# Moving the threshold of an index search from VectorE to GpSimd

## The chip, the cores and the metric

The kernel runs on one core of one Trainium2 chip. The metric is the time of one execution in microseconds (us), read on the device. Engines are called TensorE (PE in rows; its loads of the stationary operand are PEld), VectorE (DVE), ScalarE (ACT), GpSimd (POOL) and SyncE (SP). They run at the same time, each with its own queue of instructions in order, and meet at semaphores.

## The reference, cut to what matters

The reference is two transformer blocks on 1024 rows of width 1024. The change lies in the sparse attention of the first. For each query row, 8 index heads give a score for each key; keys after the query are set to -1e30; the 256 best keys are kept, and the attention of 8 heads runs over those alone:

```python
dots = einsum('bqhd,bsd->bqhs', iqb, ik) * IDX_DIM ** -0.5
score = einsum('bqh,bqhs->bqs', iwb, relu(dots))
score = where(key_pos[None, :] <= t[:, None], score, NEG_INF)
_, idx = lax.top_k(score, topk)                 # topk = 256
```

Beside it, 8 heads attend in a band of 128 keys (the window). Both results go through one output projection.

## The kernel before, in words

**Tiles and slots.** The 1024 query rows are 8 tiles of 128, taken in `ORDER` = 1, 0, 7, 6, 5, 4, 3, 2; the text numbers them 0 to 7 by their place in this order. Tile 2 looks at 8 x 128 = 1024 keys, tile 3 at 896, and so on to tile 7 at 384; tiles 0 and 1 look at 256 and 128 and need no selection. The stage is written out as a list of slots `(n, i)`: head i of tile n, with n from -1 (a run-in) to 7. Every engine has a loop over the same slots, and the order of its instructions is the order written there.

**A slot on VectorE.** It adds a bias to the logits of one head in PSUM (L2137), takes the row maximum (L2140), adds one index head's scores for tile n+2 (`index_sum`, L2118 and L2121; both inputs in SBUF), does rounds of the selection for tile n+1, takes in the banded logits of tile n+1 from PSUM (`window_scores`, L2087, slots 0 to 3), their maximum (`window_max`, L2095, slot 4) and their sum (`window_sum`, L2104 and L2106, slot 5), and inverts the sum of exponentials of the head (L2152). ScalarE computes the exponentials (L1595, and L1533 for the window), scales (L1587), and empties PSUM; TensorE makes logits (L963), adds the mask (L965), transposes (L975) and multiplies (L984); it makes the index dots (L930) and banded logits (L904) of the coming tiles. `ada_columns` (L937) multiplies a modulation matrix that streams in during tile -1, 0, 1 and 6.

**The selection.** For one tile of 128 rows the 256th best score is found bit by bit: 31 rounds after a first step that settles the sign. A round counts the scores at or above the threshold `limit` (L2038, a pass over all keys with a running sum), compares the count with `need` (L2040), and flips bits of the threshold with an integer exclusive-or (L2043, L2045 for the last). Each of the three waits for the one before. `pick_rounds` hands out the rounds: four in a slot from slot 7 of tile m-2 to slot 6 of tile m-1; for the first selection (tile 2) one or two in a slot, from tile -1 on. After the last round `pick_mask` (L2049 to L2062) makes the mask, which TensorE waits for (`picked`) ahead of the first logits of tile m.

**GpSimd in the stage.** It sets the causal corner of a tile's scores (`causal`, L2739) once all eight index heads are summed, and scales the window's probabilities by the inverted sum in two pieces of four heads (L2749, semaphore `a_r`); TensorE's `window_transposes` waits for them.

## Time and profile before

| what | value |
|---|---|
| median of the runs | 3353.16 us (3352.51 to 3362.8, 3 runs) |
| profiled execution | 3360.41 us, its span 3358.6 us |
| TensorE busy | 3095.0 us, 92% of the span, mean granted clock 0.954 |
| VectorE busy | 1375.4 us, 41% |
| ScalarE busy | 917.0 us, 27% |
| GpSimd busy | 794.3 us, 24% |
| the same, 290 to 741 us | TensorE 371.08, VectorE 399.63, ScalarE 223.05, GpSimd 28.05 of 451 us |

The busy times come from one profiled execution; the share over the span is a mean over stages with different limits. The last line is the attention stage but for its beginning. Matmuls are pipelined, so a busy TensorE need not be at its peak. A granted clock of 1.00 means TensorE's level of 2.4 GHz, 0.5 that of 1.2 GHz, and values between are mixtures.

### The profile page before, as it was taken

To read this page: it belongs to the slowest core of one execution; us is meant where nothing else is said; L and a number is where in the kernel's file an instruction comes from. 1 tells how busy PE (TensorE), PEld (TensorE's weight loads), DVE (VectorE), ACT (ScalarE), POOL (GpSimd) and SP (SyncE) were. 2 spreads that over 40 slices of the span, in tenths; PEclk is the share of its full clock that TensorE was granted. 3 is DMA by queue.
4 is the path that set the end of the run, shared out by engine and by line. 5 is a ranking of instruction groups with operands and counts; after the bars stand their busy time and mean duration, and the time that the engine had idled before them with its cause. 6 is when DMAs were issued, how large, how long until landed. Compare 5 with 4: busy or idle time off the path is not lost. (4 is left out here: it accounts for less than half of the span.)

```text
span 3358.6 us, 38525 instructions
## 1 busy us (share of the span) xinstructions
PE 3095.0 (92%) x15470; PEld 2456.3 (73%) x15470; DVE 1375.4 (41%) x2781; ACT 917.0 (27%) x1571; POOL 794.3 (24%) x322
## 2 busy tenths in 40 slices
PE   5997888788999979999999999999988999999997
PEld 4875455556778768888888847888867788888886
DVE  4038799973323262222222444124554322222226
ACT  3224455553122131111111242023432321211211
POOL 3110000001210143322333442231111232322323
PEclk9997798888999989999999999989989999999999
DMA  5224100031220111111111141100021111111112
GB/s 130 63 67 152 51 1 1 1 96 69 101 69 26 39 47 48 50 50 50 50 50 42 34 149 37 51 29 15 15 107 63 44 51 51 50 50 50 50 43 95
DMA packets 172607, 187.61 MB, mean 56 GB/s; under 512 B 24731, under 2 KB 135195, under 8 KB 172092
## 3 DMA queue, kind: packets, MB, share of 16 engines
q1 hardware_dynamic: 163552, 174.05, 16.6%
q10 hardware_dynamic: 8924, 11.74, 1.1%
q8 instruction: 91, 1.49, 0.2%
q14 instruction: 40, 0.33, 0.0%
HBM read 172.09 MB, written 13.68 MB: 55 GB/s over the span
## 5 line engine op out<-in xcount | busy, mean ns | idle before, releaser
L2707 POOL TENSOR_TENSOR weights_parts<-weights,weights_parts 128x2048 fp32r<-128x2048 f32 (+3 forms) x97 | 437.8, 4513 | 1153.0 <-ACT weights_parts L1401 1153.0
L752 PE MATMUL psum<-x_cols_parts,weights_parts 128*128 128x512 f32 x1552 | 609.0, 392 | 25.0 <-POOL weights_parts L2707 14.8
L754 PE MATMUL psum<-x_cols_parts,weights_parts 128*128 128x512 f32 x1552 | 606.8, 391 | 0.0
L754 PE MATMUL psum<-weights_parts,region_parts 128*128 128x512 f32 x992 | 387.5, 391 | 0.0
L752 PEld LDWEIGHTS psum<-x_cols_parts,weights_parts 128*128 128x128 f32 x1552 | 293.6, 189 | 89.0 <-issue 12.0
L752 PE MATMUL psum<-weights_parts,region_parts 128*128 128x512 f32 x864 | 337.4, 391 | 6.8 <-DVE region_parts L2661 5.8
L754 PEld LDWEIGHTS psum<-x_cols_parts,weights_parts 128*128 128x128 f32 x1552 | 293.5, 189 | 61.6
L753 PE MATMUL psum<-weights_parts,region_parts 128*128 128x512 f32 x864 | 337.1, 390 | 0.0
L1401 ACT ACTIVATE weights_parts<-weights 128x2048 fp32r<-128x2048 f32 (+2 forms) x98 | 181.8, 1855 | 537.7 <-DMA region<-in_bup_h_dram 141.7
L753 PE MATMUL psum<-wide_parts,weights_parts 128*128 128x512 f32 x616 | 241.1, 391 | 0.0
L754 PEld LDWEIGHTS psum<-weights_parts,region_parts 128*128 128x128 f32 x992 | 187.2, 189 | 39.1
L752 PEld LDWEIGHTS psum<-weights_parts,region_parts 128*128 128x128 f32 x864 | 162.8, 188 | 41.5 <-DVE region_parts L2661 6.3
L753 PEld LDWEIGHTS psum<-weights_parts,region_parts 128*128 128x128 f32 x864 | 162.8, 188 | 33.9
L752 PE MATMUL psum<-weights_parts,x_cols_parts 128*128 128x512 f32 (+1 forms) x448 | 171.5, 383 | 8.8 <-DVE wide_parts L2165 3.3
L753 PE MATMUL psum<-extra_parts,weights_parts 128*128 128x512 f32 x456 | 179.6, 394 | 0.0
L2038 DVE TENSOR_SCALAR_CACHE_REDUCE rows<-x_cols,rows 128x1024 bf16<-128x1024 f32 (+5 forms) x186 | 175.0, 941 | 2.9
L753 PE MATMUL psum<-weights_parts,x_cols_parts 128*128 128x512 f32 (+1 forms) x448 | 170.9, 382 | 0.0
L2284 DVE TENSOR_TENSOR x_rows<-x_rows,psum 128x512 f32<-128x512 f32 x112 | 76.9, 687 | 212.2 <-PE psum L754 212.2
L1673 ACT ACTIVATE region<-psum,region 128x512 f32<-128x512 f32 x64 | 44.2, 690 | 387.8 <-PE psum L754 387.8
L1887 ACT ACTIVATE region<-psum 128x512 f32<-128x512 f32 x84 | 50.2, 598 | 360.7 <-PE psum L754 360.7
L2650 DVE TENSOR_SCALAR region<-region 128x1024 f32<-128x1024 f32 x22 | 17.9, 814 | 318.3 <-ACT region L1887 304.9
L2277 DVE CAST region_parts<-region 128x512 fp32r<-128x512 f32 x64 | 27.3, 427 | 287.2 <-POOL region L2771 287.2
(372 smaller groups left out, 5235.7 us busy)
## 6 DMA issues: line engine op xcount, KB each, us to landing
weights<-in_ada_w_dram SPq DMA_DIRECT2D x24, 1024.0 KB, 5.2
weights<-in_ffn_up_w_dram SPq DMA_DIRECT2D x42, 512.0 KB, 4.4
weights<-in_w_up_dram SPq DMA_DIRECT2D x16, 1024.0 KB, 5.0
weights<-in_w_down_dram SPq DMA_DIRECT2D x16, 1024.0 KB, 5.0
weights<-in_m_in_w_dram SPq DMA_DIRECT2D x12, 1024.0 KB, 5.3
weights<-in_ffn_down_w_dram SPq DMA_DIRECT2D x10, 1024.0 KB, 5.0
weights<-in_xa_wkv_dram SPq DMA_DIRECT2D x4, 2048.0 KB, 8.1
weights<-in_m_in_w_dram SPq DMA_DIRECT2D x3, 2048.0 KB, 9.8
```

The costliest lines, as they stand in the source:

```text
L752: pe.matmul(o, lhsT=a_hi, rhs=b_hi, start=(first and i == 0), stop=False)
L753: pe.matmul(o, lhsT=a_hi, rhs=b_lo, start=False, stop=False)
L754: m = pe.matmul(o, lhsT=a_lo, rhs=b_hi, start=False, stop=(last and i == len(terms) - 1))
L1401: act.activation(WHI[buf][:, 0:width], WRAW[buf][:, 0:width], ACT.Copy).then_inc(s("w_hi"), 1)
L1673: act.activation(RU[:, m % 4, :], PS[:, (FT["up"] + m) % 4, :], ACT.Relu, bias=upb[:, m // 4, (m % 4) // 2:(m % 4) // 2 + 1]).then_inc(f_f ...
L1887: act.activation(dst[:, c % 2, BW * (m % 2):BW * (m % 2) + BW], PS[:, n % 4, :], ACT.Copy).then_inc(f_free, 1)
L2038: mark(dve.tensor_scalar(above[:, 0:w], v, limit, None, ALU.is_ge, ALU.add, accum_out=cnt))
L2277: dve.tensor_copy(H_HI[at], RU[:, m % 4, :]).then_inc(s("h_hi"), 1)
L2284: dve.tensor_tensor(v, v, PS[:, 4 + (TT["down"] + m) % 4, :], ALU.add).then_inc(t_free, 1)
L2650: dve.tensor_scalar(dst, src, k[:, 1:2], k[:, 3:4], ALU.mult, ALU.add).then_inc(s("taps"), 1)
L2707: pool.tensor_tensor(WLO[buf][:, 0:width], WRAW[buf][:, 0:width], WHI[buf][:, 0:width], ALU.subtract).then_inc(s("w_lo"), 1)
```

## The change

VectorE keeps the counts, the first step and the mask. The compare and the move of the threshold go to GpSimd (`next_limit`). The threshold is no longer flipped as one 32-bit integer but kept as two 16-bit halves: while the upper 16 bits are searched, GpSimd adds a step to the value of the upper half in float arithmetic and writes it as a 16-bit integer, then the same with the lower half; a float copy of the half (`so_far`) is kept for the next round. Semaphores `pk_count` (VectorE to GpSimd), `pk_limit` (GpSimd to VectorE), `pk_over` and `pk_half` (GpSimd to itself) order them. A round on GpSimd is a compare, a move that waits for it, and a copy that waits for the move; at two bits a memset is added.

VectorE's rounds are spread in a slot: one at its start, one after the row maximum, one after the index sum, the rest at its end; a round but the first waits for the threshold of the round before. A slot that begins with the first step has its rounds after the index sum and at the end. The mask waits for the last move. The window's scaling is cut into four pieces of two heads, placed between the moves of slots 5, 6 and 7; the causal corner follows the last piece.

```diff
--- before.py
+++ after.py
@@ -235,7 +235,8 @@
         equal = ROWf[:, 1536:2048].bitcast(BF16)
         order = ROWf[:, 2336:2848].bitcast(BF16)
         cnt, need, side, begun, edge, limit, over = [ROWf[:, 2848 + i:2849 + i] for i in range(7)]
-        limit_i, over_i = limit.bitcast(I32), over.bitcast(I32)
+        limit_h = limit.bitcast(mybir.dt.uint16)
+        so_far = ROWf[:, 2855:2856]
         QL = view(XTf, 7168, (NH, P))
         WB1f = WB[1][:, :, :].rearrange("p a b -> p (a b)")
         WB0f = WB[0][:, :, :].rearrange("p a b -> p (a b)")
@@ -907,7 +908,7 @@
 
             def window_transposes(m, b):
                 o = shared(("a_t", m, b))
-                pe.wait_ge(s("a_r"), 2 * m + 1 + b // 2)
+                pe.wait_ge(s("a_r"), 4 * m + 1 + b)
                 for j in range(4):
                     if ORDER[m] > 0 or j % 2 == 1:
                         ins = pe.transpose(o[:, j * P:j * P + P], SB[:, 2 * b + j // 2, (j % 2) * P:(j % 2) * P + P], ident[:, :])
@@ -2033,16 +2034,11 @@
                 settled()
                 mark(dve.tensor_scalar(v, v, side, None, ALU.mult))
 
-            def pick_bit(b, w, v):
-
-                mark(dve.tensor_scalar(above[:, 0:w], v, limit, None, ALU.is_ge, ALU.add, accum_out=cnt))
-                settled()
-                mark(dve.tensor_scalar(over_i, cnt, need, float(1 << b), ALU.is_lt, ALU.mult))
-                settled()
-                if b > 0:
-                    mark(dve.scalar_tensor_tensor(limit_i, limit_i, 1 << (b - 1), over_i, ALU.bitwise_xor, ALU.bitwise_xor))
-                else:
-                    mark(dve.tensor_tensor(limit_i, limit_i, over_i, ALU.bitwise_xor))
+            def pick_bit(m, i, w, v):
+
+                if i > 1:
+                    dve.wait_ge(s("pk_limit"), (BITS - 1) * (m - FIRST) + i - 1)
+                dve.tensor_scalar(above[:, 0:w], v, limit, None, ALU.is_ge, ALU.add, accum_out=cnt).then_inc(s("pk_count"), 1)
 
             def pick_mask(m, w, v):
 
@@ -2061,21 +2057,22 @@
                     dve.wait_ge(s("d_l"), NH * (m - 1))
                 dve.tensor_tensor(MSK[:, m % 2, 0:w], above[:, 0:w], equal[:, 0:w], ALU.subtract).then_inc(s("picked"), 1)
 
-            def pick(m, first, last):
+            def pick(m, i):
 
                 w = (ORDER[m] + 1) * P
                 v = score[:, m % 2, 0:w]
-                for i in range(first, last):
-                    if i == 0:
-                        dve.wait_ge(s("ix_c"), m - FIRST + 1)
-                    settled()
-                    if i == 0:
-                        pick_side(m, w, v)
-                    else:
-                        pick_bit(BITS - 1 - i, w, v)
-                    if i == BITS - 1:
-                        settled()
-                        pick_mask(m, w, v)
+                settled()
+                if i == 0:
+                    dve.wait_ge(s("ix_c"), m - FIRST + 1)
+                    pick_side(m, w, v)
+                else:
+                    pick_bit(m, i, w, v)
+
+            def picked_mask(m):
+
+                w = (ORDER[m] + 1) * P
+                dve.wait_ge(s("pk_limit"), (BITS - 1) * (m - FIRST + 1))
+                pick_mask(m, w, score[:, m % 2, 0:w])
 
 
 
@@ -2128,6 +2125,15 @@
             settled()
             for n, i in A_SLOTS:
                 g, m = NH * n + i, n + 1
+                rounds = pick_rounds(n, i)
+                todo = list(range(rounds[1], rounds[3])) if rounds else []
+
+                def next_pick():
+                    if todo:
+                        pick(rounds[0], todo.pop(0))
+
+                if todo and todo[0] > 0:
+                    next_pick()
                 if 0 <= g < NH * NT:
                     b = ORDER[n]
                     L = (b + 1) * P
@@ -2138,22 +2144,24 @@
                 if 0 <= g < NH * NT:
                     dve.wait_ge(s("d_lb"), g + 1)
                     dve.tensor_reduce(nmd[:, i:i + 1], pair, AX.X, ALU.max, negate=True).then_inc(s("d_m"), 1)
+                if todo and todo[0] > 0:
+                    next_pick()
                 if n + 2 > FIRST and picking(n + 2):
                     index_sum(n + 2, i)
+                next_pick()
                 if i == 4 and 0 <= m < NT:
                     window_max(m)
-                rounds = pick_rounds(n, i)
-                if rounds:
-                    pick(rounds[0], rounds[1], rounds[2])
                 if i < 4 and 0 <= m < NT:
                     window_scores(m, i)
                 if 0 <= g < NH * NT:
                     dve.wait_ge(s("d_e"), g + 1)
                     dve.reciprocal(dend[:, i:i + 1], dend[:, i:i + 1]).then_inc(s("d_r"), 1)
-                if rounds:
-                    pick(rounds[0], rounds[2], rounds[3])
                 if i == 5 and 0 <= m < NT:
                     window_sum(m)
+                while todo:
+                    next_pick()
+                if rounds and rounds[3] == BITS:
+                    picked_mask(rounds[0])
                 t = g - NH * (NT - 1) - 2
                 if 0 <= t < NT:
                     if t == 0:
@@ -2739,14 +2747,51 @@
                 pool.affine_select(out=v, in_=v, compare_op=ALU.is_ge, fill=NEG, base=0,
                                    pattern=[[-1, P]], channel_multiplier=1).then_inc(s("ix_c"), 1)
 
+            def next_limit(m, i):
+
+                b, at = BITS - 1 - i, (BITS - 1) * (m - FIRST) + i
+                pool.wait_ge(s("pk_count"), at)
+                half = limit_h[:, 1:2] if b > 15 else limit_h[:, 0:1]
+                c = b % 16
+                pool.tensor_scalar(over, cnt, need, -float(1 << c), ALU.is_lt, ALU.mult).then_inc(s("pk_over"), 1)
+                if b == BITS - 2:
+                    pool.memset(so_far, float(1 << c)).then_inc(s("pk_half"), 1)
+                if b == 16:
+                    pool.memset(limit_h[:, 0:1], float(1 << 15)).then_inc(s("pk_half"), 1)
+                pool.wait_ge(s("pk_over"), at)
+                pool.wait_ge(s("pk_half"), BITS * (m - FIRST) + i + (b <= 16))
+                pool.tensor_scalar(half, over, so_far, float(1 << c >> 1), ALU.add, ALU.add).then_inc(s("pk_limit"), 1)
+                pool.wait_ge(s("pk_limit"), at)
+                if b == 16:
+                    pool.memset(so_far, float(1 << 15)).then_inc(s("pk_half"), 1)
+                elif b > 0:
+                    pool.tensor_copy(so_far, half).then_inc(s("pk_half"), 1)
+
+            def window_scale(m, c):
+                w0, v = P if ORDER[m] == 0 else 0, slice(2 * c, 2 * c + 2)
+                if c == 0:
+                    pool.wait_ge(s("a_d"), m + 1)
+                pool.tensor_tensor(SB[:, v, w0:], SB[:, v, w0:], over_last(den[:, v], 2 * P - w0), ALU.mult).then_inc(s("a_r"), 1)
+
             causal(FIRST)
-            for m in range(NT):
-                if m > FIRST and picking(m):
-                    causal(m)
-                w0 = P if ORDER[m] == 0 else 0
-                pool.wait_ge(s("a_d"), m + 1)
-                for h in (0, 4):
-                    pool.tensor_tensor(SB[:, h:h + 4, w0:], SB[:, h:h + 4, w0:], over_last(den[:, h:h + 4], 2 * P - w0), ALU.mult).then_inc(s("a_r"), 1)
+            for n, i in A_SLOTS:
+                m, rounds = n + 1, pick_rounds(n, i)
+                todo = list(range(max(rounds[1], 1), rounds[3])) if rounds else []
+                scales = {5: (0,), 6: (1, 2), 7: (3,)}.get(i, ()) if 0 <= m < NT else ()
+                if i == 7 and scales:
+                    window_scale(m, 3)
+                if i == 7 and n + 2 > FIRST and picking(n + 2):
+                    causal(n + 2)
+                for j, r in enumerate(todo):
+                    next_limit(rounds[0], r)
+                    if i == 6 and scales and j in (0, 2):
+                        window_scale(m, 1 + j // 2)
+                if i == 6 and scales:
+                    for j in (0, 2):
+                        if j >= len(todo):
+                            window_scale(m, 1 + j // 2)
+                if i == 5 and scales:
+                    window_scale(m, 0)
             low_block(WO0)
             low_block(WO0 + 1)
             low_block(WO0 + 2)
```

## Rows read from the trace of the kernel before

**Rows 1.** Stretches of single tiles: from:to, length, busy (PE to POOL), clock, DMA

```profile
288.50:321.00 32.50, 25.59 (x491) 18.72 (x490) 30.97 (x88) 17.32 (x64) 2.04 (x2) 0.87 0.72 229
...
462.90:544.50 81.60, 68.98 (x353) 44.09 (x354) 74.68 (x184) 41.32 (x84) 4.62 (x3) 0.90 0.00 1
```

**Rows 2.** Waits of VectorE, 371.2 to 741 us: total, times, longest

```profile
DVE extra L2087 <- PE psum L904: 14.0, 10, 2.8
```

**Rows 3.** Waits of TensorE, 371.2 to 741 us

```profile
PE psum L963 <- DVE mask_rows L2062: 24.9, 5, 6.2
PE psum L975 <- ACT region L1587: 18.9, 5, 5.1
```

**Rows 4.** Two stretches of tile 3, columns as in rows 1

```profile
470.00:500.00 30.00, 26.90 (x164) 17.36 (x164) 25.76 (x68) 15.27 (x29) 0.00 (x0) 1.00 0.00 1
500.00:544.50 44.50, 35.15 (x164) 22.95 (x163) 42.54 (x101) 23.38 (x52) 4.33 (x2) 0.85 0.00 1
```

**Rows 5.** VectorE in order of time, tile 3 slot 2: start, us, instruction, idle

```profile
497.67 0.69 DVE L2087 SCALAR_TENSOR_TENSOR extra<-psum,x_cols 128x512 f32<-128x512 f32 x1 [2.42 <-PE psum L904]
```

**Rows 6.** Groups of VectorE by line, 371.2 to 741 us

```profile
L2040 DVE TENSOR_SCALAR rows<-rows 128x1 int32<-128x1 f32 x155 | 33.2, 214 | 5.5
L2043 DVE SCALAR_TENSOR_TENSOR rows<-rows 128x1 int32<-128x1 int32 x150 | 26.4, 176 | 5.1
```

**Rows 7.** VectorE in order of time, tile 3 slots 4 and 5

```profile
517.75 0.16 DVE L2152 RECIPROCAL rows<-rows 128x1 f32<-128x1 f32 x1
517.86 1.01 DVE L2038 TENSOR_SCALAR_CACHE_REDUCE rows<-x_cols,rows 128x768 bf16<-128x768 f32 x1
...
519.36 1.01 DVE L2038 TENSOR_SCALAR_CACHE_REDUCE rows<-x_cols,rows 128x768 bf16<-128x768 f32 x1
...
520.75 0.42 DVE L2137 TENSOR_TENSOR psum<-psum,x_cols 128x256 f32<-128x256 f32 x1
...
522.21 0.88 DVE L2121 SCALAR_TENSOR_TENSOR x_cols<-extra,rows,x_cols 128x640 f32<-128x640 f32 x1
```

**Rows 8.** All engines in order of time, GpSimd's causal corner for tile 4

```profile
464.44 1.01 DVE L2121 SCALAR_TENSOR_TENSOR x_cols<-extra,rows,x_cols 128x768 f32<-128x768 f32 x1
...
465.59 0.29 POOL L2739 TENSOR_SCALAR_AFFINE_SELECT x_cols<-x_cols 128x128 f32<-128x128 f32 x1 [14.19 <-DVE x_cols L2121]
465.93 0.95 DVE L2027 TENSOR_SCALAR_CACHE_REDUCE rows<-x_cols 128x768 bf16<-128x768 f32 x1 [0.49 <-issue]
```

**Rows 9.** GpSimd in order of time, start of the program

```profile
1.23 0.29 POOL L2701 TENSOR_SCALAR_AFFINE_SELECT ident<-ident 128x128 f32<-128x128 f32 x1 [0.24 <-POOL ident L2699]
```

**Rows 10.** Groups of GpSimd by line and shape, whole span

```profile
L2707 POOL TENSOR_TENSOR weights_parts<-weights,weights_parts 128x984 fp32r<-128x984 f32 x2 | 4.6, 2303 | 20.4 <-ACT weights_parts L1401 20.4
...
L2749 POOL TENSOR_TENSOR extra<-extra,rows 128x512 f32<-128x512 f32 x2 | 2.0, 1042 | 35.7 <-DVE rows L2106 35.7
...
L2707 POOL TENSOR_TENSOR weights_parts<-weights,weights_parts 128x656 fp32r<-128x656 f32 x1 | 1.6, 1593 | 9.4 <-ACT weights_parts L1401 9.4
...
L2846 POOL MEMSET region<- 128x1 f32 x1 | 0.1, 99 | 0.0
```

**Rows 11.** All engines in order of time, before the first selection

```profile
253.09 2.28 DVE L2127 TENSOR_TENSOR x_cols<-x_cols,rows 128x2048 f32<-128x2048 f32 x1
253.32 2.21 POOL L2739 TENSOR_SCALAR_AFFINE_SELECT x_cols<-x_cols 128x128 f32<-128x128 f32 x1 [53.34 <-DVE x_cols L2121]
```

**Rows 12.** VectorE in order of time, tile 0, one slot apart

```profile
289.30 1.27 DVE L2038 TENSOR_SCALAR_CACHE_REDUCE rows<-x_cols,rows 128x1024 bf16<-128x1024 f32 x1
...
293.78 1.27 DVE L2038 TENSOR_SCALAR_CACHE_REDUCE rows<-x_cols,rows 128x1024 bf16<-128x1024 f32 x1
```

**Rows 13.** VectorE in order of time, tile 3 slot 6, while GpSimd scales

```profile
530.65 1.29 DVE L2121 SCALAR_TENSOR_TENSOR x_cols<-extra,rows,x_cols 128x640 f32<-128x640 f32 x1
...
533.15 0.55 DVE L2043 SCALAR_TENSOR_TENSOR rows<-rows 128x1 int32<-128x1 int32 x1
```

**Rows 14.** VectorE in order of time, tile 1 slot 6

```profile
361.10 1.15 DVE L2121 SCALAR_TENSOR_TENSOR x_cols<-extra,rows,x_cols 128x896 f32<-128x896 f32 x1 [4.08 <-ACT extra L1562]
```

## The prediction

> **What bounds the stage.** Three views are read in this order: stretches, waits, timeline. The edit touches only the attention stage, about 255 to 741 us; the work behind it is unchanged, so what the stage gains or loses I carry to the end one to one. In the stretches [rows 1] VectorE is busy 74.68 of 81.60 us while tile 3 is worked on, and 30.97 of 32.50 us in tile 0: nearly full, so it looks like the bound. The waits correct that. From tile 2 on VectorE waits 14.0 us in ten places for the banded logits of TensorE [rows 2], and TensorE waits 24.9 us for five selection masks and 18.9 us for ScalarE [rows 3]. Both wait, so the bound changes hands. Two stretches of tile 3 show where [rows 4]: from 470 to 500 us, slots 0 to 2, TensorE is busy 26.90 of 30 us at granted clock 1.00 (its 2.4 GHz level) and VectorE 25.76; from 500 to 544.5 us VectorE is busy 42.54 of 44.5 and TensorE 35.15. The hand-over is the last long wait of VectorE in that tile, 2.42 us before the banded scores of slot 2 [rows 5]. So in tiles 2 to 6, while the mask of the next tile is being sought, TensorE catches up from the mask to slot 2; from there to the next mask VectorE sets the pace. Time saved on VectorE counts only in this second part; time lost in the first part is covered up to VectorE's own waits there (those 14.0 us over five tiles).
>
> **A round before.** In the stretch of the last five masks there are 155 rounds; the compare costs 33.2 us and the move 26.4 us of VectorE [rows 6]. The timeline gives the true price, pauses included [rows 7]: a count runs 517.86 to 518.87, and the next count starts at 519.36, so 0.49 us lie between two counts in a row. When something else follows, it starts at once after the move: 519.36 + 1.01 = 520.37 to 520.75, 0.38 us. A slot of four rounds has two of each: 1.74 us.
>
> **A round after: the trip.** VectorE pays only the count; it then pays whatever part of the way VectorE, GpSimd compare, GpSimd move, VectorE is not covered by other work before the next count. I call that way a trip. No row has a compare of one column on GpSimd, so I build it. From the end of a VectorE instruction to a GpSimd start: 464.44 + 1.01 = 465.45 to 465.59, 0.14 us; from a GpSimd end to VectorE: 465.88 to 465.93, 0.05 us [rows 8]. From one GpSimd instruction to a second that waits for it: 0.24 us [rows 9]. The instructions: 656 and 984 columns of one line took 1593 and 2303 ns, a slope of 2.16 ns a column and a fixed part of 0.17 us; a memset of one column took 99 ns, which is the floor; the affine select of 128 columns, 0.29 us, is the ceiling [rows 8, 10]. I take the fixed part, since it comes from an operation that reads and writes like these two. Trip = 0.14 + 0.17 + 0.24 + 0.17 + 0.05 = 0.77 us. Bounds: 0.14 + 0.10 + 0.14 + 0.10 + 0.05 = 0.53, and 0.14 + 0.29 + 0.24 + 0.29 + 0.05 = 1.01. An uncovered trip thus costs more than the 0.49 it replaces; only covered trips win.
>
> **Which trips are covered.** In the new order a slot runs: count 1, bias add and row maximum, count 2, index sum, count 3, banded scores (slots 0 to 3) or window maximum (4), reciprocal, window sum (5), count 4. After count 4 comes count 1 of the next slot with nothing between: bare, 0.77. After count 1 lie the bias add and the maximum, about 1.5 us (520.75 to 522.21 [rows 7]): covered. After count 3: covered by window maximum or sum in slots 4 and 5, all but about 0.10 by the banded scores in slot 3 (0.69 us [rows 5]), bare but for the reciprocal in slot 6, which takes 0.11 (517.75 to 517.86 [rows 7]): 0.65 is left. The mask waits one bare trip.
>
> After count 2 lies the index sum, about 0.9 us, long enough on paper. But it reads two tensors in SBUF and is issued before GpSimd's compare can start. At 253.09 VectorE runs such an instruction for 2.28 us, and the affine select that starts at 253.32, normally 0.29 us, takes 2.21 and ends 0.16 after it [rows 11]. The Trainium skill states this as a rule (SBUF — State Buffer, "Who interferes with whom"): a VectorE instruction with two SBUF inputs and a GpSimd instruction that reads SBUF shut each other out for the whole instruction. The trace agrees here; with the rule the sum below comes to -8 us, without it to -18. So after the index sum there remain 0.16 + 0.24 + 0.17 + 0.05 = 0.62 us: of the cover nearly nothing is left.
>
> **The sum for one tile, from the banded scores of slot 2 to the mask.** Before: two rounds left of slot 2 (0.49 + 0.38), slots 3 to 6 (4 x 1.74), and 0.11 more at the last because the mask waits for its move: 7.94 us. After: bare starts of slots 3 to 6 and the mask, 5 x 0.77 = 3.85; index sums 4 x 0.62 = 2.48; slot 3 0.10; slot 6 0.65: 7.08. Also count 3 of slot 2 moves ahead of the banded scores, under TensorE's catching up; it takes 1.01 us at 768 columns [rows 7] and 1.27 at 1024 [rows 12], so on the same line 1.15 at 896 and 0.87, 0.74 and 0.61 for the three narrower ones: 4.4 us in all, 3.8 of it in tiles 2 to 5.
>
> **The window scaling.** Before, GpSimd scaled in two pieces just beside slot 6's work and VectorE paid for it: an index sum of 1.29 us where the one a slot earlier took 0.88 [rows 7], and a move that took 0.55 [rows 13] where the mean is 0.18 [rows 6], about 0.7 us. After, four pieces of 1.04 us [rows 10] lie between the moves. The pieces of slot 6 run under counts but hold up the next compare by 0.2 to 0.5 us, and the last is free to start just as the mask begins, whose operations use the same way into SBUF: I charge 1.0 us there. Net +0.8 a tile.
>
> So tiles 2 to 5, with index sums, give 4 x (7.08 - 7.94 + 0.8) - 3.8 = -4.0 us. Tile 6, the last with a search, has no index sum, so count 3 follows count 2 at the full trip: 7.68 - 7.94 + 0.8 - 0.6 = -0.1. The catching-up part (slot 7 to count 2 of slot 2) holds two rounds apart and two slots and a half, 5.6 us outside the counts before and 5 bare trips, 3 index sums and two scores, 5.9, after; with the moved count it grows by about 1.2 us a tile, 6 in all, under waits of 14.0 [rows 2]: nothing to pay.
>
> **The first selection** (255 to 371 us) has one or two rounds a slot. In tile 0 a slot of two rounds took 4.48 us, from the count at 289.30 to that at 293.78 [rows 12]; after, it holds two counts of 1.27, a trip that bias add and maximum just cover, and one that the scores cover in part, each 0.77 to 0.8: 4.1. Slots 0 to 3 gain 0.37 each, slots 4 and 5, where window work covers a whole trip, about 0.7 and 0.4, slots 6 and 7 0.25 each: -3.1 in all, of which I count -2.5, as the ada loads already run at 229 GB/s there [rows 1]. Its last round stood behind a 4.08 us wait for ScalarE [rows 14] and now comes before it: 1.27 + 0.38, -1.7. The slots ahead of tile 0 end in a wait of VectorE for TensorE: nothing.
>
> **Total:** -4.0 - 0.1 - 2.5 - 1.7 = -8 us. The profiled execution took 3360.4 us, 3358.6 of it span; it is 7 us above the median of 3353.16, and I apply the difference to the median: **3345 us**. What a measurement can tell from no change is 0.3%, 10 us.
>
> **Rivals.**
> (A) The forecast, 0.38, its own range 3337 to 3353.
> (B) GpSimd's one-column reads slip past the index sum, or the trip is near its floor. For it speaks that the blocked select had 128 columns; against, that nothing shows a small read passing. Without 0.62 four times in four tiles: -10 more, 3335. With a 0.53 trip a tile's path is 5 x 0.53 + 4 x 0.45 + 0.41 = 4.86 instead of 7.08, -11 more: 3334. Chance 0.24.
> (C) Slower: each compare and move fetches a per-partition operand (the needed count, the half so far) besides its tensor, and costs like the affine select, trip 1.01. The path of a tile becomes 5 x 1.01 + 4 x 0.74 + 0.34 + 0.89 = 9.24, +11 over five tiles with a little for the last; the catching-up part grows by 3.2 us a tile, 16 in all, past the unevenly spread 14.0 us of waits [rows 2], +4; tile 0 +4: in all -8 + 19 = +11, 3364. Between the ends the sum moves 8 us for each 0.1 of trip, so it turns at a trip of about 0.87 and is measurable as slower from 1.0. For it: no row has such an operand on GpSimd; against: the fixed part of 0.17 already holds two reads. Chance 0.25. The Trainium skill (GPSIMD Engine Reference, "Performance pitfalls for Q7 kernels") gives about 102 cycles for a read command that does not overlap the one before; by an estimate from that page two operands would add 0.17 us and the time would be 3359, which no run here shows.
> (D) VectorE is relieved, but the later window maximum (two counts and two trips further back in slot 4) delays ScalarE's eight exponentials and so TensorE, which waits for ScalarE there already [rows 3], in a stretch where its granted clock is only 0.85 [rows 4]: the gain is given back, 3353. Chance 0.13.
>
> **Range and chances.** From both gains of B together (3325) to C with trips of 1.1 (3372). Of A a little under half is beyond 10 us faster, all of B too; C is mostly slower. Faster 0.41, within 0.3% 0.34, slower 0.25.
>
> **What would show it.** Right: VectorE's busy time falls by about 70 us in the stage while the stage shrinks by under 15; idle time before the count line, released by GpSimd's move, of 0.6 to 0.9 us some eighteen times a tile; compares that lie as long as the index sum; mask operations stretched once a tile by scaling. Wrong: compares that end during an index sum (B); idle of over 1 us before counts with nothing on VectorE (C); longer waits of TensorE for the exponentials' engine (D); or VectorE waiting after slot 2, which would move the hand-over.

## The result: 1% slower, and the profile after

The kernel after took 3387.59 us (median of 4 runs, 3384.44 to 3393.21), the kernel before 3352.93 beside it: ratio 1.0097, 95% interval 1.0081 to 1.0112. The forecast was 3345, its range 3325 to 3372. The profiled execution of after has a span of 3387.7 us, of before 3358.6; the spans differ by 29.1 us, and the last selection mask starts at 769.32 us instead of 738.84, 30.5 us later. So in this pair the whole loss is there when the last mask is made, and the work behind it neither adds nor gives back much, as assumed (2618.4 us after, 2619.8 before). Over the profiles of all fourteen kernels that remainder varies from 2610 to 2620 us, so a difference of a few us between two spans says nothing of the stage; below, stages are compared by their own length.

VectorE was relieved, as meant: in tile 3, from mask to mask, it is busy 63.09 of 87.50 us where it was busy 74.68 of 81.60 [rows 1]. Stretches of after (columns as in rows 1): the tile, slots 0 to 2, and the rest, which answer to [rows 1, 4]:

```profile
466.20:553.70 87.50, 70.17 (x348) 45.01 (x352) 63.09 (x119) 41.42 (x84) 31.90 (x99) 0.89 0.00 1
479.00:509.00 30.00, 24.12 (x135) 16.07 (x136) 19.62 (x38) 11.76 (x23) 9.78 (x35) 0.89 0.00 1
509.00:553.70 44.70, 34.64 (x164) 22.44 (x166) 35.26 (x64) 24.70 (x53) 19.62 (x55) 0.92 0.00 1
```

The second part (VectorE's) has its length of before, 44.7 us for 44.5. What grew lies ahead of it, where TensorE's granted clock was 1.00 [rows 4] and is now 0.89. Waits of VectorE and of TensorE in after, first mask to last (engine, line, who is waited for: total, times, longest); L2084 answers to [rows 2], L964 and L976 to [rows 3]:

```profile
DVE rows L2041 <- POOL rows L2763: 75.4, 97, 1.4
DVE extra L2084 <- PE psum L905: 21.7, 10, 3.0
DVE rows L2158 <- ACT region L1596: 11.8, 10, 2.8
DVE rows L2045 <- POOL rows L2763: 4.7, 5, 1.2
...
PE psum L976 <- ACT region L1588: 25.1, 5, 7.4
PE psum L931 <- DVE extra L2084: 16.0, 8, 3.4
PE psum L964 <- DVE mask_rows L2058: 15.5, 5, 3.9
```

Two things are to be seen. VectorE waits 80.1 us for trips, in counts (L2041) and masks (L2045). And its waits for TensorE, which the prediction meant to use up as cover, did not shrink: 14.0 became 21.7, with 11.8 for ScalarE's exponentials, which had been 1.9. TensorE in turn waits 16.0 us ahead of its index dots (L931) until VectorE has read the banded scores out of the one shared PSUM bank. Before, that was 6.9:

```profile
PE psum L930 <- DVE extra L2087: 6.9, 6, 1.7
```

The growth is in slot 0: there the five tiles have 10.5 us of it after (and 2.9 more at L914 in tile 6), and had 1.0 before; the rest is in slot 3, 5.5 and 5.9.

The five tiles with a search, cut at the starts of the masks (L2058) and of the banded scores of slots 0 and 2 (L2084), sums in us, each as before > after. Behind the length, VectorE's waits split it (for trips, for TensorE, for ScalarE); the rest is its own work with small gaps:

| part | length | trips | TensorE | ScalarE | rest |
|---|---|---|---|---|---|
| mask to scores of slot 0 | 69.8 > 84.3 | 0 > 18.2 | 1.4 > 0 | 1.9 > 6.5 | 66.5 > 59.6 |
| scores of slot 0 to slot 2 | 91.2 > 100.9 | 0 > 17.3 | 12.6 > 21.7 | 0 > 1.1 | 78.6 > 60.8 |
| scores of slot 2 to next mask | 207.3 > 212.0 | 0 > 44.5 | 0 > 0 | 0 > 5.3 | 207.3 > 162.1 |

So 24.2 of 28.9 us were lost in the catching-up part (the first two lines), for which the forecast had said "nothing to pay".

How it looks in tile 3, slot 0. All engines of after in order of time (start, duration, instruction, idle time before it and its releaser); the scores are the fourth line:

```profile
481.09 1.09 PE L976 MATMUL psum<-ident,region 128*128 128x128 f32 x8
482.67 0.54 POOL L2756 TENSOR_SCALAR rows<-rows 128x1 f32<-128x1 f32 x1 [1.44 <-DVE rows L2041]
483.74 1.01 DVE L2041 TENSOR_SCALAR_CACHE_REDUCE rows<-x_cols,rows 128x768 bf16<-128x768 f32 x1 [0.70 <-POOL rows L2763]
484.68 0.69 DVE L2084 SCALAR_TENSOR_TENSOR extra<-psum,x_cols 128x512 f32<-128x512 f32 x1
485.42 2.07 PE L931 MATMUL psum<-region 64*128 64x512 f32 x2 [3.24 <-DVE extra L2084]
487.42 3.78 PE L985 MATMUL psum<-region 128*128 128x128 f32 x16
```

The same three steps of before, one view of VectorE and one of TensorE:

```profile
477.19 0.68 DVE L2087 SCALAR_TENSOR_TENSOR extra<-psum,x_cols 128x512 f32<-128x512 f32 x1
...
477.93 1.12 PE L930 MATMUL psum<-region 64*128 64x512 f32 x2
478.98 2.05 PE L984 MATMUL psum<-region 128*128 128x128 f32 x16
```

Before, the scores were read just as TensorE came to need the bank: no wait. After, from mask to scores 18.45 us pass instead of 14.90; TensorE stands 3.24 us and then runs the same matmuls in 2.07 and 3.78 us for 1.12 and 2.05, its 1.2 GHz level. Tiles 4 and 5 show the same (waits of 3.44 and 3.18).

The waits for ScalarE are another thing. They stand ahead of the reciprocals (L2158) of slots 6 and 7, on both sides of a mask, and not behind the scores of slot 0. Slot 7 of tile 2, just behind the mask of tile 3, after and then before:

```profile
473.13 0.16 DVE L2158 RECIPROCAL rows<-rows 128x1 f32<-128x1 f32 x1 [1.10 <-ACT region L1596]
```

```profile
468.01 1.01 DVE L2038 TENSOR_SCALAR_CACHE_REDUCE rows<-x_cols,rows 128x768 bf16<-128x768 f32 x1
...
469.40 0.15 DVE L2152 RECIPROCAL rows<-rows 128x1 f32<-128x1 f32 x1
```

Before, a round ran between the first step and the reciprocal while ScalarE computed the exponentials. In the new order that round stands behind the reciprocal, and VectorE idles.

### The profile page after: what moved, and what is told of

Same layout as the page of the kernel before. It is cut to its first block and busy times, and to the rows that moved or that the text cites. A ratio compares the mean times of both kernels' runs of the same rounds, so it can differ in the third digit from the quotient of the medians.

```text
span 3387.7 us, 39075 instructions
## 1 busy us (share of the span) xinstructions
PE 3106.9 (92%) x15446; PEld 2467.3 (73%) x15470; DVE 1308.3 (39%) x2409; ACT 917.3 (27%) x1571; POOL 953.4 (28%) x902
## 5 line engine op out<-in xcount | busy, mean ns | idle before, releaser
L755 PE MATMUL psum<-weights_parts,region_parts 128*128 128x512 f32 x992 | 387.4, 391 | 0.0
L2041 DVE TENSOR_SCALAR_CACHE_REDUCE rows<-x_cols,rows 128x1024 bf16<-128x1024 f32 (+5 forms) x186 | 175.0, 941 | 83.2 <-POOL rows L2763 82.1
L1888 ACT ACTIVATE region<-psum 128x512 f32<-128x512 f32 x84 | 50.2, 598 | 361.8 <-PE psum L755 361.8
L2816 POOL TENSOR_TENSOR region<-region 128x512 f32<-128x512 f32 x64 | 66.5, 1039 | 276.3 <-ACT region L1674 276.3
```

Of the source, the lines that this page charges most:

```text
L755: m = pe.matmul(o, lhsT=a_lo, rhs=b_hi, start=False, stop=(last and i == len(terms) - 1))
L1888: act.activation(dst[:, c % 2, BW * (m % 2):BW * (m % 2) + BW], PS[:, n % 4, :], ACT.Copy).then_inc(f_free, 1)
L2041: dve.tensor_scalar(above[:, 0:w], v, limit, None, ALU.is_ge, ALU.add, accum_out=cnt).then_inc(s("pk_count"), 1)
L2816: pool.tensor_tensor(v, v, v, ALU.mult).then_inc(s("squared"), 1)
```

## Experiments

**Theory 1 (order):** one round more (and, with GpSimd, its trips) stands ahead of slot 0's bias add and banded scores; TensorE is waiting for just these, stalls and loses its clock. **Theory 2 (trips):** trips of 0.93 us where a round's tail took 0.49 or 0.38; wherever they aren't covered, they are paid.

All ratios are to the kernel before, measured beside each kernel; its own median there lay between 3351.75 and 3356.24 us, so ratios are to be compared and not times. The columns on the right split the stretch from first to last mask of the profiled execution by VectorE's waits: trips (for GpSimd's move), others (for TensorE and ScalarE), and the rest, its own work with small gaps.

| kernel | us | ratio, 95% | stretch | trips | others | own |
|---|---|---|---|---|---|---|
| before | 3352.93 | 1 | 368.3 | 0 | 15.9 | 352.4 |
| after | 3387.59 | 1.0097 (1.0081 to 1.0112) | 397.2 | 80.1 | 34.6 | 282.5 |
| order only | 3371.18 | 1.0057 (1.0041 to 1.0074) | 387.4 | 0 | 34.7 | 352.7 |
| GpSimd only | 3383.62 | 1.0082 (1.0057 to 1.0107) | 399.9 | 93.4 | 22.1 | 284.4 |
| rotated | 3366.86 | 1.0043 (1.0026 to 1.0059) | 379.5 | 81.7 | 14.5 | 283.3 |
| scores early | 3385.11 | 1.0099 (1.0082 to 1.0116) | 400.3 | 94.5 | 21.7 | 284.1 |
| longer trip | 3396.60 | 1.0129 (1.0108 to 1.0150) | 406.4 | 108.8 | 12.2 | 285.4 |
| clock kept | 3380.44 | 1.0071 (1.0053 to 1.0089) | 390.7 | 79.8 | 28.2 | 282.7 |
| late, slot 0 | 3371.34 | 1.0054 (1.0039 to 1.0070) | 385.3 | 0 | 23.4 | 361.9 |
| late, slot 1 | 3356.75 | 1.0001 (0.9992 to 1.0011) | 368.6 | 0 | 7.2 | 361.4 |
| last round only | 3351.83 | 0.9990 (0.9981 to 0.9999) | 363.1 | 0 | 22.3 | 340.8 |
| the same, fourteen idle matmuls | 3347.17 | 0.9971 (0.9959 to 0.9982) | 363.7 | 0 | 23.8 | 339.9 |
| the same, nine idle matmuls | 3351.44 | 0.9990 (0.9978 to 1.0001) | 361.8 | 0 | 22.0 | 339.8 |
| before, nine idle matmuls | 3356.00 | 1.0002 (0.9993 to 1.0011) | 374.4 | 0 | 21.8 | 352.6 |

Read the second line against the first: the relief is 69.9 us, the trips cost 80.1, other waits 18.7 more. So trips cost 10 us more than they relieve (theory 2) and other waits 19. Not all of the 19 is what theory 1 describes: 7.7 are waits for TensorE's banded logits, 9.9 are reciprocals that wait for ScalarE (1.9 became 11.8), 1.1 another wait for ScalarE. Both come of the new order.

**Order only.** Compare and move stay on VectorE; only the places change.

```diff
+                if todo and todo[0] > 0:
+                    next_pick()
                 if 0 <= g < NH * NT:
                     b = ORDER[n]
...
+                if todo and todo[0] > 0:
+                    next_pick()
                 if n + 2 > FIRST and picking(n + 2):
                     index_sum(n + 2, i)
+                next_pick()
```

> The kernel before, with compare and move still on VectorE and the scaling as it was, but with the rounds in the order of the kernel after (head of the slot, behind the row maximum, behind the index sum, the end) and the mask behind the last. Theory 1 (order) expects a loss without any trip: one round of 1.5 us more ahead of the scores of slot 0 and the bias adds a round later, so 1.5 to 3 us in each of five tiles, 3360 to 3368 us, with TensorE's wait for the banded scores grown. Theory 2 (trips) expects the time of before, 3353 us.

3371.18 us: over half of the loss without one trip. Its waits, in the order of the list of after, are those of after:

```profile
DVE extra L2087 <- PE psum L904: 20.1, 11, 3.4
DVE rows L2162 <- ACT region L1595: 12.7, 10, 5.2
...
PE psum L930 <- DVE extra L2087: 14.6, 7, 2.9
```

The 34.7 us of other waits equal after's 34.6. Against before, 6.1 of them are new for TensorE and 12.7 for ScalarE, which neither theory had named. The loss was larger than the 15 us expected at most.

**GpSimd only.** Rounds in pairs in the places of before.

```diff
-                if todo and todo[0] > 0:
-                    next_pick()
...
-                next_pick()
                 if i == 4 and 0 <= m < NT:
                     window_max(m)
+                while todo and todo[0] < rounds[2]:
+                    next_pick()
```

> The kernel after, with compare and move on GpSimd and the scaling in four pieces, but with the rounds in pairs in the places of before (two behind the index sum, two behind the reciprocal). Each slot then has two or three bare trips of 0.93 us where a pair of rounds had 0.49 and 0.38. Worked out over the part from the scores of slot 2 to the mask: 0.3 in slot 2, 0.4 in slot 3, 0.9 in each of slots 4 to 6 and 0.4 ahead of the mask, 3.8 us a tile, 19 in five, and 4 for the scaling. Theory 1 (order) expects the scores of slot 0 only some 1.5 us later than before, mostly covered: 3372 to 3382 us. Theory 2 (trips) expects every bare trip to be paid, those of slots 7 to 2 as well, another 2.5 us a tile and the first selection: above the kernel after, 3390 to 3400 us.

3383.62, just past theory 1's range; nearly all of it is trips (93.4, net 25.4). The two losses do not add up to after's (in the stretch 19.1 and 31.6 us, after 28.9); 13 us of the difference are trips that the new order does cover (80.1).

**Rotated.** As after, but no round at the head of a slot; one behind the banded scores instead.

```diff
-                if todo and todo[0] > 0:
-                    next_pick()
                 if 0 <= g < NH * NT:
...
                     window_scores(m, i)
+                next_pick()
```

> The kernel after, but no count stands at the head of a slot: the four stand behind the row maximum, behind the index sum, behind the banded scores and at the end, so that one count less is ahead of the bias add and of the scores. One bare trip a slot is left, as in the kernel after (before the third became bare, the fourth is now covered by the bias add and the maximum). Theory 1 (order) expects the scores of slot 0 back near their time of before and with them 20 to 30 us: 3357 to 3367 us. Theory 2 (trips) expects the same number of bare trips to cost the same: 3383 to 3390 us.

3366.86: 0.54% back, 18 us, with as many trips (81.7). In tile 3 the scores of slot 0 come 15.36 us behind the mask, TensorE has no wait, and it keeps its speed:

```profile
481.27 0.68 DVE L2084 SCALAR_TENSOR_TENSOR extra<-psum,x_cols 128x512 f32<-128x512 f32 x1
482.01 1.12 PE L931 MATMUL psum<-region 64*128 64x512 f32 x2
```

Other waits are 14.5, as before the change, and only 2.0 of them are for ScalarE: a count stands ahead of the reciprocal again, so this run cures both kinds of wait and does not part them. What is left of the loss in the stretch is trips; the first mask also comes 3.8 us later than before (374.36 for 370.54).

**Scores early.** As after, with the banded scores moved up.

```diff
                     dve.tensor_reduce(nmd[:, i:i + 1], pair, ...
+                if i < 4 and 0 <= m < NT:
+                    window_scores(m, i)
...
-                if i < 4 and 0 <= m < NT:
-                    window_scores(m, i)
```

> The kernel after, but VectorE's banded scores of slots 0 to 3 move ahead of the second count, to right behind the row maximum; nothing else changes. Theory 1 (order): the 34 us that the kernel after lost are lost because two counts, an index sum and two trips stand ahead of the banded scores of slot 0, so that TensorE gets its shared bank back late, waits (3.24 us at 485.42 in tile 3) and then runs at the lower clock. It expects TensorE's index dots to wait for under 1 us there, and 4 tiles x about 6 us back: 3360 to 3370 us. Theory 2 (trips): each trip through GpSimd takes 0.93 us where a round took 0.49 or 0.38, and the sum of the bare ones is the loss; there are as many as before or one more a slot (the reciprocal alone covers the third), so it expects no gain: 3386 to 3395 us.

3385.11, no gain: theory 1's number missed. Its mechanism did act: mask to slot 2 fell from 185.2 to 165.2 us (161.0 before), and VectorE's waits for TensorE from 21.7 to 9.6, while those of the reciprocals stayed (12.1). But the scores no longer cover the third trip, so trips grew by 14.4 to 94.5, and the work passed over now comes behind the scores. A cure for one term raised the other; the rotation does not.

**Late ahead of slot 0, late in slot 1.** Two idle counts on VectorE in the kernel before, some 9 us in five tiles, at two places: as below at the head of slot 0, and with `i == 1` behind the banded scores of slot 1.

```diff
+                if i == 0 and n >= FIRST and picking(n + 1):
+                    for _ in range(2):
+                        settled()
+                        w = (ORDER[n + 1] + 1) * P
+                        mark(dve.tensor_scalar(above[:, 0:w], score[:, (n + 1) % 2, 0:w], limit, ...
```

> The kernel before, with two more counts on VectorE (idle work, 1.0 us each in tile 3, some 9 us in all five tiles) at the head of slot 0 of tiles 2 to 6, ahead of the bias add, in the part in which the prediction took VectorE's lateness as covered by its own waits of 14.0 us for TensorE. If it is covered, the time stays at 3352 us, within 3. Theory 1 (order) says that TensorE waits for just these scores and is only made later, by the 9 us and the clock that it then loses: 3360 to 3368 us.

> The kernel before, with the same two more counts in the same five tiles, but in slot 1, behind its banded scores, so ahead of the waits of VectorE for TensorE in slot 2 (2.42 us in tile 3). Here the waits lie behind the added work and TensorE waits for nothing of it until the scores of slot 2. Theory 1 (order) expects most of it to be covered: 3352 to 3356 us. If every us of VectorE is paid in this part (no slack anywhere), 3361 us.

3371.34 and 3356.75: ahead of slot 0 the 9 us cost 18 (ratio 1.0054), behind its scores nothing (1.0001). VectorE's waits for TensorE, first with the counts at the head of slot 0, then in slot 1, where they swallow 8.7 of the 9 us (14.0 became 5.3):

```profile
DVE extra L2087 <- PE psum L904: 18.3, 10, 2.9
```

```profile
DVE extra L2087 <- PE psum L904: 5.3, 8, 2.1
```

And TensorE in tile 3 with the counts at the first place:

```profile
477.34 1.74 PE L930 MATMUL psum<-region 64*128 64x512 f32 x2 [1.93 <-DVE extra L2087]
479.02 3.78 PE L984 MATMUL psum<-region 128*128 128x128 f32 x16
```

So the cover of 14.0 us exists, but only behind the scores of slot 0. Lateness ahead of them isn't covered by VectorE's waits: it makes them longer. TensorE's waits for the scores of slot 0 grow from 1.0 to 9.0 us in the five tiles, while the reciprocals' waits stay at 1.9: here theory 1 acts alone.

**Clock kept.** As after, with twelve idle matmuls (KEEP) in TensorE's wait of slot 0, tiles 3 to 5.

```diff
+                if i == 0 and n in (3, 4, 5):
+                    for _ in range(KEEP):
+                        pe.matmul(PS[:, 6, 256:256 + P], lhsT=ident[:, :], rhs=ident[:, :], start=True, stop=True)
                 job("ix0")
```

> The kernel after, and TensorE runs twelve 128-column matmuls more, whose result nobody reads, in slot 0 of tiles 3 to 5, where it waits 3.24, 3.44 and 3.18 us for VectorE's banded scores of that slot. They should take about 3.1 us at the 2.4 GHz level and so fill that wait. Behind it in the kernel after the two index dots took 2.07 us and sixteen value matmuls 3.78 (1.12 and 2.05 in the kernel before at the same place). If the lower clock behind the wait is a share of the loss by the order (theory 1), these fall back to 1.12 and 2.05 and some 3 us come back in each of three tiles: 3375 to 3381 us. If only the late scores count and not the clock, nothing changes: 3385 to 3390 us. Theory 2 (trips) expects 3385 to 3390 us too.

3380.44. In tile 3 TensorE fills the wait and the work behind it takes 1.12 and 2.05 us again:

```profile
482.40 2.84 PE L1015 MATMUL psum<-ident 128*128 128x128 f32 x24
485.81 1.12 PE L932 MATMUL psum<-region 64*128 64x512 f32 x2 [0.57 <-DVE extra L2088]
486.87 2.05 PE L986 MATMUL psum<-region 128*128 128x128 f32 x16
```

The stretch shrinks by 6.6 us, other waits by 6.4, nearly all of it waits for TensorE (21.7 became 15.6): about a third of the 19 us is the lower clock. This rests on the two traces; the intervals of the two ratios overlap.

**Longer trip.** The rotated kernel and one copy more in each trip.

```diff
                 pool.wait_ge(s("pk_over"), at)
+                pool.tensor_copy(over_2, over).then_inc(s("pk_over_2"), 1)
+                pool.wait_ge(s("pk_over_2"), at)
```

> The rotated kernel (its order costs nothing more, its trips remain) with one instruction more on GpSimd in each trip, a copy of one column between compare and move: 0.18 us and a gap of 0.09, so 0.27 us a trip. The rotated kernel has 106 counts or masks from the first mask to the last ahead of which VectorE waits for GpSimd. If a trip is paid wherever it is not covered, 106 x 0.27 = 29 us are added, less what the waits of VectorE for TensorE (12.5 us there) swallow: 3383 to 3396 us. If only the part behind the scores of slot 2 pays (five tiles with some 14 such waits each), 19 us: 3386 us. If trips were not what costs the rotated kernel its 15 us, less than 5 us are added: below 3372 us.

3396.60: by the ratios 0.86% or 29 us more than rotated, for 0.27 us a trip; 27 are in the waits for trips (81.7 to 108.8). With the order cured, trips are paid nearly one to one.

**Last round only.** The kernel before; of each slot only the last round, whose trip lies under the next bias add and maximum, goes to GpSimd, which copies the half so far ahead of the count and then compares and moves as in after.

```diff
+def gives(n, rounds):
+    return n >= 0 and rounds[3] < BITS
...
+                if give:
+                    given[give] = own[0]
+                    dve.tensor_scalar(above[:, 0:w], v, limit, ... accum_out=cnt).then_inc(s("pk_count"), 1)
+                    return
```

> The kernel before, in its own order and with its own scaling, but the last round of a slot is compared and moved on GpSimd: seven of the 31 rounds of a mask, those whose trip lies under the bias add and the row maximum of the next slot (some 1.5 us against a trip of 0.93). The others stay on VectorE. Theory 1 (order) and theory 2 (trips) agree here that a trip that is wholly covered pays: 0.38 us in each of slots 7 and 0 to 5, of which slots 2 to 5 lie where VectorE sets the pace, 4 x 0.38 x 5 tiles = 7.6, with about 2 in the first selection: 3340 to 3347 us. If the 0.38 us that VectorE saves are lost again to TensorE, 3352 us; if the longer way to the next count is not covered, above 3355 us.

3351.83, ratio 0.9990: a gain of at most 0.2%, smaller than expected. No count waits; the trip lies under the maximum:

```profile
503.76 0.43 DVE L2149 TENSOR_TENSOR psum<-psum,x_cols 128x256 f32<-128x256 f32 x1
503.94 0.31 POOL L2764 TENSOR_SCALAR rows<-rows 128x1 f32<-128x1 f32 x1 [0.90 <-DVE rows L2046]
504.22 1.09 DVE L2152 TENSOR_REDUCE rows<-psum 128x1 f32<-128x896 f32 x1
504.35 0.31 POOL L2770 TENSOR_SCALAR rows<-rows 128x1 uint16<-128x1 f32 x1
```

VectorE's own work fell by 11.6 us, its other waits rose by 6.4 (4.7 for TensorE, 1.7 for ScalarE): half is given back.

**Filling the wait for the mask.** TensorE runs at its lower level behind each mask, so idle matmuls were put ahead of that wait: fourteen (KEEP) and nine on the kernel of the last experiment, nine on the kernel before.

```diff
                 if picking(n):
+                    if g == NH * n and n > FIRST:
+                        for _ in range(KEEP):
+                            pe.matmul(PS[:, 6, 256:256 + P], lhsT=ident[:, :], rhs=ident[:, :], start=True, stop=True)
                     pe.wait_ge(s("picked"), n - FIRST + 1)
```

> The kernel that gives only the last round of a slot to GpSimd, and TensorE runs fourteen 128-column matmuls whose result nobody reads before it waits for the mask of tiles 3 to 7 (waits of 5.88, 4.04, 5.61, 3.35 and 4.26 us in that kernel's trace). Behind such a wait TensorE ran at its 1.2 GHz level for about 6.5 us (456.73 to 463.2: two matmuls of 512 columns in 2.05 us, 1.02 at the next head), which costs some 3 us. If TensorE's catching up is what VectorE waits for in slots 1 and 2 (18.7 us), as theory 1 has it, up to 3 us a tile come back: 3338 to 3347 us. If these waits don't set the pace, 3350 to 3354 us.

> The kernel with the last round of a slot on GpSimd and nine idle matmuls (fourteen in the one before) ahead of the wait for the mask. The fourteen took 4.99 and 4.83 us in tiles 3 and 4 and ended 1.5 and 1.4 us behind the mask, at 456.44 and 535.89. Nine take 3.2 us at that speed and end before the mask. If the level of the clock behind the wait counts, the two tiles win 1.5 us each on the fourteen: 3341 to 3346 us, and VectorE's waits for TensorE from the first mask to the last fall below 20 us (23.8 with ScalarE's). If the clock falls again in the rest of the wait, or TensorE's speed there isn't what counts, 3348 to 3353 us.

> The kernel before with the same nine idle matmuls ahead of the wait for the mask of tiles 3 to 7 and nothing else. It parts the two gains: if TensorE's clock behind the mask sets VectorE's waits in slots 1 and 2 (14.0 us), some 2 us come back in each of four or five tiles: 3343 to 3348 us. If only the relief of VectorE counted in the two kernels before it, no change: 3351 to 3355 us.

3347.17 us (0.9971), 3351.44 (0.9990) and 3356.00 (1.0002). The first is the best ratio measured, but that the filling made it so is not shown: its stretch from first to last mask is 363.7 us for 363.1 without filling, the shorter filling, which should have been better, had the ratio of no filling, and the filling alone gives nothing. In its profile the stretch is even 6 us longer than before, 374.4 for 368.3, and TensorE's waits for the scores of slot 0 are 8.3 us instead of 1.0. Why can be read in tile 5: TensorE's clock in the two stretches behind the mask, with the filling and then before (columns as in rows 1), and the wait between them:

```profile
619.00:631.00 12.00, 9.71 (x62) 6.45 (x62) 10.89 (x34) 5.91 (x12) 0.29 (x1) 1.00 0.01 1
631.00:650.00 19.00, 16.56 (x92) 11.34 (x93) 13.65 (x44) 7.54 (x16) 0.00 (x0) 0.82 0.00 1
...
631.88 1.47 PE L931 MATMUL psum<-region 64*128 64x384 f32 x2 [2.21 <-DVE extra L2091]
```

```profile
616.50:629.00 12.50, 11.51 (x56) 7.39 (x56) 11.06 (x35) 5.22 (x11) 0.29 (x1) 0.74 0.00 0
629.00:645.20 16.20, 14.64 (x101) 10.01 (x101) 13.51 (x42) 8.39 (x17) 0.00 (x0) 1.00 0.00 1
```

TensorE comes sooner to slot 0, waits there 2.21 us for the banded scores, and is at the lower level behind that wait instead of behind the mask (0.74 then 1.00 became 1.00 then 0.82). At the scores of slot 0 the two engines arrive together: TensorE early gained nothing here, VectorE late cost both (the idle counts above).

## Why the prediction was wrong, by its own steps

**The failed step** is the catching-up part: "it grows by about 1.2 us a tile, 6 in all, under waits of 14.0 [rows 2]: nothing to pay". The growth was seen, and the moved count named, but only at slot 2, where the part ends; that the same move puts a round more ahead of the scores of slot 0 was not. The error is what the waits of VectorE mean: 12.6 of the 14.0 us lie in slots 1 and 2, behind the scores of slot 0, and TensorE's chain there starts from those scores. Cover counts only if it comes before the added work is needed. That TensorE stood only 1.0 us at slot 0 before, so that the scores came just in time, was not looked at.

Measured: 24.2 us in place of 0. VectorE's own path grew by 10.8 (35.5 of trips for 24.7 of relief; the forecast's 6 becomes about 11 at the trip measured below). The waits, which were to swallow this, grew as well: by 7.7 for TensorE and by 5.8 for ScalarE. That lateness ahead of slot 0's scores is paid, and about twice, is shown by the idle counts. The waits for ScalarE were at nothing in the forecast; the order-only kernel has them without a trip, but no run takes them away alone.

**The trip** was mis-sized: 0.93 us, not 0.77. The parts can be read at one bare trip of tile 3, whose count before it ended at 498.52 with compare and move between (498.62 for 0.31, 499.02 for 0.30):

```profile
498.62 0.31 POOL L2756 TENSOR_SCALAR rows<-rows 128x1 f32<-128x1 f32 x1 [3.56 <-DVE rows L2041]
499.02 0.30 POOL L2763 TENSOR_SCALAR rows<-rows 128x1 uint16<-128x1 f32 x1
499.45 1.01 DVE L2041 TENSOR_SCALAR_CACHE_REDUCE rows<-x_cols,rows 128x768 bf16<-128x768 f32 x1 [0.93 <-POOL rows L2763]
```

0.10 + 0.31 + 0.09 + 0.30 + 0.13. Compare and move cost like the affine select of 0.29 [rows 8], which was the ceiling, while the gap between them is 0.09 and not 0.24 [rows 9]. This is rival C's condition, at a trip between its 0.87 and 1.01; by the forecast's 8 us for each 0.1 such a trip gives 3358, so the trip alone is not the loss. Groups of GpSimd in after (mean ns of one behind the bar's busy time):

```profile
L2756 POOL TENSOR_SCALAR rows<-rows 128x1 f32<-128x1 f32 x186 | 69.7, 374 | 238.6 <-DVE rows L2041 237.8
...
L2768 POOL CAST rows<-rows 128x1 f32<-128x1 uint16 x174 | 31.9, 183 | 11.7
```

A copy of one column takes 0.18 us, 0.13 less than compare or move. That this difference is the operand per partition is likely but not shown: no run has the same instruction without it. The Trainium skill (GPSIMD Engine Reference, "Performance pitfalls for Q7 kernels") gives about 102 cycles for a small read command that does not overlap the one before; the estimate from it was 0.17 us for two operands, the trace has 0.26 for two such differences.

**The part behind the scores of slot 2** was forecast at -4.1 us and came out at +4.6. By the prediction's own path, 0.16 more for five bare trips and for slots 3 and 6, and 0.08 for four index sums, make 1.4 us a tile, 7 in five: -4.1 + 7 = +3. The mechanism was right, the size of the trip was not. The rest fits the waits for ScalarE at the reciprocal of slot 6, 5.3 us in five tiles and none before: they lie where a bare trip would have been paid, but the one of tile 2, 2.83 us, is longer than that.

**The index sum gives no cover**: right. The compare is stretched to the end of the index sum, and 0.70 us remain where 0.62 were forecast:

```profile
502.79 0.88 DVE L2118 SCALAR_TENSOR_TENSOR x_cols<-extra,rows,x_cols 128x640 f32<-128x640 f32 x1
502.97 0.87 POOL L2756 TENSOR_SCALAR rows<-rows 128x1 f32<-128x1 f32 x1 [1.44 <-DVE rows L2041]
504.36 1.01 DVE L2041 TENSOR_SCALAR_CACHE_REDUCE rows<-x_cols,rows 128x768 bf16<-128x768 f32 x1 [0.70 <-POOL rows L2763]
```

The rule of the Trainium skill (SBUF — State Buffer, "Who interferes with whom") holds for a read of a single column too, so rival B fell at its first half; the second, a trip near 0.53, did not come either.

**The scaling** in the mask's way: right. The equality of the mask takes 1.43 us beside a scaling piece of 1.04, for 0.61 before; the step after it takes 0.68 as before:

```profile
547.66 1.04 POOL L2774 TENSOR_TENSOR extra<-extra,rows 128x512 f32<-128x512 f32 x1
547.69 1.43 DVE L2046 TENSOR_SCALAR rows<-x_cols,rows 128x768 bf16<-128x768 f32 x1
549.15 0.68 DVE L2048 TENSOR_SCALAR rows<-x_cols,rows 128x768 bf16<-128x768 f32 x1
```

**The first selection** was forecast at -4.2 and its mask came 1.6 us later. The last round does stand ahead of the index sum's wait for ScalarE now (4.08 us before [rows 14], 2.88 after). But the mask, which stood ahead of the reciprocal of slot 6, now stands behind it, and this reciprocal waits 3.49 us for ScalarE. After, and the same reciprocal before, behind its mask of 370.54:

```profile
360.47 1.45 DVE L2118 SCALAR_TENSOR_TENSOR x_cols<-extra,rows,x_cols 128x896 f32<-128x896 f32 x1 [2.88 <-ACT extra L1563]
365.42 0.16 DVE L2158 RECIPROCAL rows<-rows 128x1 f32<-128x1 f32 x1 [3.49 <-ACT region L1596]
```

```profile
371.15 0.15 DVE L2152 RECIPROCAL rows<-rows 128x1 f32<-128x1 f32 x1
```

From 253 us to the first mask VectorE is busy 83.4 us for 93.2, but waits 20.5 us for ScalarE where it waited 10.8, of which 11.5 and 0.2 are at reciprocals of the heads. No run tried this part by itself.

**Rival D**: TensorE's waits for ScalarE's normalised exponentials grew, 18.9 to 25.1, but the rotated kernel has 25.3 of them and no more of VectorE's other waits than before (14.5), so they were not what was paid. What grew instead are VectorE's own waits for the exponentials, which no rival had.

The terms close: -4.1 to +4.6, 0 to +24.2 and -4.2 to +1.6 are 38.7 us; -8.3 + 38.7 = 30.4, and the last mask is 30.5 us late. The order makes the larger part of the loss (19.1 us in the stretch without one trip), the trips the rest; neither alone. Of the order's part theory 1's stall of TensorE is shown; the share of the waits for ScalarE can be read but was not tried alone.

## What to carry to other kernels

A wait is cover only for work that is issued behind whatever its releaser is itself waiting for; ask of each wait what the other engine's chain starts from, and test it with idle work at two places. A round trip to another engine for two tiny instructions cost 0.93 us here: count how many are wholly covered by instructions that don't share the way into SBUF before handing any over; here even handing over only those gave at most 0.2%. When places are moved to cover a latency, look first at what other engines wait for in the slot where the shift begins, and at what the moved work had itself covered: here a round had hidden ScalarE's exponentials.

## What the runs showed of the hardware beyond that

One-column instructions on GpSimd took 0.10 us (memset), 0.18 (copy) and 0.31 (with an operand per partition), 0.09 apart when the second waits for the first. Behind the waits of slot 0 shown above, 1.93 us with the idle counts and 3.24 in after, TensorE ran the same sixteen value matmuls in 3.78 us, its 1.2 GHz level; behind the one filled down to 0.57 us, in 2.05. Taking the lower level away at slot 0 gave back 6.6 us; taking it away behind the mask only moved it to slot 0 (tile 5), so the granted clock of one stretch did not tell what a faster TensorE would be worth.
